# Head variance by one square, a VectorE sum and a GpSimd power, and the attention's second maximum moved

## What was changed

In the retention stage ScalarE squares a tile's 8 head rows with one instruction of 128x512 in place of eight with a sum each; VectorE sums the squares and scales them with epsilon (`variance`); GpSimd raises the result to the power -1/2; the root on ScalarE and the reciprocal on VectorE go. In the attention, TensorE waits for ScalarE's copies of the transposed groups before the whole of score map 1 and not before its last 256 columns alone, and VectorE takes the maximum of map 1 behind, not ahead of, the output's sum (third head) and the low part of the output (fourth head).

```diff
--- before.py
+++ after.py
@@ -256,7 +256,7 @@
             b_tab=32, gate_tanh=4, roped_ps=12, roped=12, d_tab=16,
             states_zero=1, tr_ps=NTILE, v_tok=NTILE, k_tok=NTILE, vw=NTILE, vw_fwd=NTILE, kv_ps=NTILE, state=NTILE - 1, kv_fwd=NTILE - 1,
             state_fwd=NTILE - 1,
-            sc_ps=NTILE, masked=NTILE, y_ps=NTILE, y_mid=NTILE, y_root=NTILE, y_norm=NTILE,
+            sc_ps=NTILE, masked=NTILE, y_ps=NTILE, y_mid=NTILE, y_sq=NTILE, y_var=NTILE, y_pow=NTILE, y_norm=NTILE,
             yt_ps=NTILE, yb_sum=NTILE, yb_hi=NTILE, yb_done=NTILE,
             a_tab=32, stk_tab=16, swapped=16 * 4 * (P // 16), cosed=12, rot=12, rot_hi=12, rot_lo=12, stk_ps=48, stk_act=36, stk_dve=12,
             a_ps=8, a_out=8, vt_ps=NTILE, vt_done=NTILE, g_tanh=2 * FPARTS[0], ffn_hi=2 * FPARTS[0], ffn_lo=2 * FPARTS[0],
@@ -990,11 +990,11 @@
                         pe.wait_ge(s("exps"), 2 * n + (c - 1) + before("exps"))
                     if shape is not None:
                         modulation_end(*shape)
+                    if c and NG == 3 and not (isinstance(r, int) and n < 2):
+
+                        pe.wait_ge(s("wt"), NG * n - NG + before("wt"))
                     for k0 in range(0, keys, 512):
                         k1 = min(k0 + 512, keys)
-                        if c and k0 == 1024 and not (isinstance(r, int) and n < 2):
-
-                            pe.wait_ge(s("wt"), NG * n - NG + before("wt"))
                         last = mm(slot(c)[:, k0:k1], Qst[:, 2 * h + c, bass.ds((t_first + r) * P, P)],
                                   Kst[:, 2 * h + c, k0:k1], start=True, stop=True)
                     last.then_inc(s("scores"), 1)
@@ -1772,11 +1772,10 @@
                     if n >= 2:
                         gated_hi(n - 2)
                     act.wait_ge(S["y_mid"], at("y_mid", l) + n + 1)
-                    for g in range(8):
-                        last = A(SW[:, g * 64:(g + 1) * 64], ysum[n % 2][:, g * 64:(g + 1) * 64], ACT.Square,
-                                 accum_out=st8[:, 2, g:g + 1])
-                    own.link(last)
-                    A(st8[:, 3, :], st8[:, 2, :], ACT.Sqrt, scale=1.0 / 64, bias=epsv[:, 0:1]).then_inc(S["y_root"], 1)
+                    if n:
+
+                        act.wait_ge(S["y_var"], at("y_var", l) + n)
+                    A(SW[:, 0:512], ysum[n % 2], ACT.Square).then_inc(S["y_sq"], 1)
                     for c in a_out_at(l, n, 1):
                         a_chunk_out(c)
                 for c in a_out_at(l, NTILE - tq, 0):
@@ -2179,11 +2178,11 @@
                             out_norm(r - 1)
                         if h or not first:
                             combine(*back(r, h, 1))
-                        maxima(r, h, 1)
                         if h == 2 and not first:
                             out_sum(r - 1)
                         if h == 3 and not first:
                             out_lo(r - 1)
+                        maxima(r, h, 1)
 
 
                 per = 4 + 8 + 1 + 2
@@ -2383,6 +2382,7 @@
                 tq = t0 // P
                 NQ = NTILE - tq
                 y8 = lambda n: ysum[n % 2].rearrange("p (g e) -> p g e", g=8)
+                s8 = SW[:, 0:512].rearrange("p (g e) -> p g e", g=8)
                 c8 = ycross.rearrange("p (g e) -> p g e", g=8)
                 b8 = lambda ap: ap.rearrange("p (g e) -> p g e", e=1).to_broadcast([P, 8, 64])
 
@@ -2420,10 +2420,14 @@
                     own.link(TS(st8[:, 1, :], st8[:, 0, :], 1.0 / 64, None, ALU.mult))
                     TT(y8(n), y8(n), b8(st8[:, 1, :]), ALU.subtract).then_inc(S["y_mid"], 1)
 
+                def variance(n):
+                    dve.wait_ge(S["y_sq"], at("y_sq", l) + n + 1)
+                    own.link(RED(st8[:, 2, :], s8, AX.X, ALU.add))
+                    TS(st8[:, 3, :], st8[:, 2, :], 1.0 / 64, 1e-6, ALU.mult, ALU.add).then_inc(S["y_var"], 1)
+
                 def normalise(n):
-                    dve.wait_ge(S["y_root"], at("y_root", l) + n + 1)
-                    own.link(nc.vector.reciprocal(st8[:, 1, :], st8[:, 3, :]))
-                    TT(y8(n), y8(n), b8(st8[:, 1, :]), ALU.mult).then_inc(S["y_norm"], 1)
+                    dve.wait_ge(S["y_pow"], at("y_pow", l) + n + 1)
+                    TT(y8(n), y8(n), b8(st8[:, 2, :]), ALU.mult).then_inc(S["y_norm"], 1)
 
                 def gated(n):
 
@@ -2453,6 +2457,8 @@
                     for v in (18, 19, 20):
                         if n == a_tile(l, v) + 1:
                             lo_part(u0 + v + 2, v % 2, KD)
+                    if 1 <= n <= NQ:
+                        variance(n - 1)
                     if n + tq + 1 < NTILE:
                         forward_state(n + tq + 1)
                     if n >= 2:
@@ -2687,6 +2693,10 @@
                         pool.wait_ge(S["kv_ps"], at("kv_ps", l) + i - 1)
                     TT(heads(vw_fwd[:, (i % 2) * 256:(i % 2) * 256 + 256]), heads(vtok[:, B_ORDER[i], :]), by_head(8, 0),
                        ALU.mult).then_inc(S["vw_fwd"], 1)
+
+                for n in range(NTILE - t0 // P):
+                    pool.wait_ge(S["y_var"], at("y_var", l) + n + 1)
+                    TT(st8[:, 2, :], st8[:, 3, :], nhalf[:, 0:1].to_broadcast([P, 8]), ALU.pow).then_inc(S["y_pow"], 1)
 
                 pool.wait_ge(S["a_tab"], at("a_tab", l) + 32)
                 for i, c0, c1 in rotary(l):
```

## What the kernel has to compute

```
def _diff_attend(q, k, v, lam):
    s = jnp.einsum('bhcqd,bhckd->bhcqk', q, k) * (A_DQK ** -0.5)
    p = jax.nn.softmax(s, axis=-1)                       # c = 0, 1: two score maps for each head
    w = p[:, :, 0] - lam * p[:, :, 1]
    return jnp.einsum('bhqk,bhkd->bhqd', w, v)           # 4 heads, then an RMS norm per head

def _head_layer_norm(y, dtype, eps=1e-6):                # retention: 4 heads x 2 directions, width 64
    mu = jnp.mean(y, axis=-1, keepdims=True)
    var = jnp.mean(jnp.square(y - mu), axis=-1, keepdims=True)
    return (y - mu) * lax.rsqrt(var + eps)

yB = silu(gF) * _head_layer_norm(yf) + silu(gB) * _head_layer_norm(flip(yb))
```

## Baseline

| | |
|---|---|
| median of 3 runs | 3159.22 us (3156.76 to 3162.3) |
| the profiled execution | 3156.76 us, span 3154.9 us |
| TensorE busy | 2883.1 us, 91% |
| VectorE busy | 1951.7 us, 62% |
| ScalarE busy | 1238.2 us, 39% |
| GpSimd busy | 561.6 us, 18% |
| TensorE's mean granted clock | 0.961 |

### Profiler output for the unedited kernel

How to read it: one execution, slowest core, us unless ns; L and a number is a source line. 1 busy time by engine, 2 the same in 40 slices (tenths; PEclk the granted TensorE clock), 3 DMA queues, 4 the chain that set the end, 5 groups by cost and what they waited for, 6 DMA issues and landing times.

```text
span 3154.9 us, 47187 instructions
## 1 busy us (share of the span) xinstructions
PE 2883.1 (91%) x17730; PEld 1617.4 (51%) x17730; DVE 1951.7 (62%) x2706; ACT 1238.2 (39%) x2368; POOL 561.6 (18%) x449
## 2 busy tenths in 40 slices
PE   5999887888899999999998899987889999999997
PEld 3555643554545556757755554544554434444443
DVE  5976786882575304626646686778864673374765
ACT  5212456773543213313324311447753542231332
POOL 0021010001318101202212004010003160121211
PEclk8999996999999999999999799999989999999998
DMA  5211111221143321111141311113322432111133
GB/s 211 74 41 36 36 46 70 86 78 67 55 147 133 107 87 41 41 41 50 45 147 41 143 44 41 44 42 112 109 79 80 137 103 76 51 56 52 54 140 115
DMA packets 69316, 248.95 MB, mean 79 GB/s; under 512 B 9248, under 2 KB 10016, under 8 KB 69152
## 3 DMA queue, kind: packets, MB, share of 16 engines
q1 hardware_dynamic: 68000, 241.44, 22.6%
q10 hardware_dynamic: 1152, 5.24, 0.4%
HBM read 221.75 MB, written 19.92 MB: 77 GB/s over the span
## 4 chain that ended last, share of the span: by engine, by line
PE 60%; issue 20%; DVE 11%; ACT 5%; DMA 2%; POOL 1%; SPq 0%; DVEq 0%; POOLq 0%; ACTq 0%
PE PS L801 38%; PE PS L970 16%; DVE wlo L1925 3%; PE PS L822 2%; DVE R L2102 1%; ACT whi L1418 1%; DVE R L2089 1%; PE PS L1175 1%; ACT SW L1776 1%; DMA R<-in_w_ada 1%; DMA stage<-in_w_gu 1%; ACT X L1535 1%; ACT R L1533 1%; DVE X L2378 1%; PE PS L1220 1%
## 5 line engine op out<-in xcount | busy, mean ns | idle before, releaser
L801 PE MATMUL PS<-R,whi 128*128 128x512 f16 (+1 forms) x4992 | 1359.2, 360 | 47.1 <-DVE wlo L1925 30.8
L801 PE MATMUL PS<-R,wlo 128*128 128x512 f16 (+1 forms) x2496 | 896.4, 359 | 0.0
L801 PEld LDWEIGHTS PS<-R,whi 128*128 128x128 f16 x4992 | 487.5, 99 | 550.8 <-issue 51.7
L970 PE MATMUL PS<-R,whi 128*128 128x256 f16 (+2 forms) x2352 | 510.2, 326 | 0.3 <-DVE wlo L1938 0.3
L1925 DVE SCALAR_TENSOR_TENSOR wlo<-stage,whi 128x1024 f16<-128x1024 f32 (+1 forms) x204 | 283.4, 1390 | 362.0 <-ACT whi L1418 361.1
L801 PEld LDWEIGHTS PS<-R,wlo 128*128 128x128 f16 x2496 | 246.2, 99 | 242.5 <-issue 10.7
L970 PE MATMUL PS<-R,wlo 128*128 128x256 f16 (+2 forms) x1176 | 319.1, 326 | 0.0
L970 PEld LDWEIGHTS PS<-R,whi 128*128 128x128 f16 x2352 | 230.1, 98 | 152.5 <-DVE wlo L1938 0.8
L1418 ACT ACTIVATE whi<-stage 128x1024 f16<-128x1024 f32 (+1 forms) x204 | 210.4, 1032 | 135.3 <-PE PS L801 85.0
L2128 DVE TENSOR_REDUCE tiny<-PS 128x1 f32<-128x1280 f32 (+1 forms) x144 | 197.1, 1369 | 37.4 <-PE PS L998 35.7
L1954 DVE TENSOR_TENSOR X<-X,PS 128x256 f32<-128x256 f32 (+2 forms) x294 | 150.8, 549 | 93.4 <-PE PS L970 93.2
(11 more groups left out here) (227 smaller groups left out, 3570.3 us busy)
## 6 DMA issues: line engine op xcount, KB each, us to landing
stage<-in_w_gu SPq DMA_DIRECT2D x120, 512.0 KB, 3.8
X<-in_w_ada SPq DMA_DIRECT2D x60, 512.0 KB, 3.3
stage<-in_w_down SPq DMA_DIRECT2D x48, 512.0 KB, 3.4
stage<-in_w_in SPq DMA_DIRECT2D x44, 512.0 KB, 3.3
stage<-in_w_out SPq DMA_DIRECT2D x32, 512.0 KB, 3.2
h_save<-R SPq DMA_DIRECT2D x24, 640.0 KB, 5.3
R<-h_save SPq DMA_DIRECT2D x24, 640.0 KB, 4.9
T<-in_w_ada SPq DMA_DIRECT2D x20, 512.0 KB, 3.6
```

The costliest lines, as they stand in the source:

```text
L801: last = mm(slot(into, t0, t1)[:, c0 - t0:c1 - t0], w[:, j, k, :], row, start=(k == 0 and q == 0), stop=(k == K - 1 and q == 2))
L970: last = mm(s_bank(nf, t, o, n), w[:, j, k0 + k, :], row, start=(k == 0 and x == 0), stop=(k == PAIRS - 1 and x == 2))
```

## Forecast, written ahead of the run

VectorE and ScalarE's chain together end a retention tile; VectorE is the attention's serial engine. Retention 13 us plus attention 9, 20 and 4 us make 46 us slower, less a little for overlap: 3200 us, range 3170 to 3224 us.

## On the chip

Change in run time: +0.56%.

The changed kernel takes 3178.81 us (median of 5 runs, 3177.44 to 3185.14) where the kernel before takes 3162.30 us (median of 5) beside it: ratio 1.0056, interval 1.0044 to 1.0068, 17.7 us by the ratio. The profiled execution has a span of 3174.1 us, 19.2 us over that of before. ScalarE's busy time fell from 1238.2 to 1204.1 us, VectorE's rose from 1951.7 to 1966.2 us and GpSimd's from 561.6 to 590.4 us; TensorE's stayed (2883.1 and 2880.1 us). None of these sums says where the time went.

What follows compares the result with a forecast made beforehand.

Steps and rivals of the forecast that it cites:

- both of its halves: Retention stage, 13 us slower; attention stage, 9, 20 and 4 us slower for three delays.
- the scores' wait: Attention: scores of map 1 wait as a whole, second maximum about 0.15 us later on 60 heads, 9 us.
- the low part: Attention, fourth head: the output's low part ahead of the maximum adds 0.3 us a tile, 4 us.
- the retention stages: Normalisation later by 0.5 us on twelve tiles and 1.2 us on six that split a weight, 13 us.
- the power: Retention: GpSimd power of 1.01 us, of which forward states and low part cover 0.9 us.
- the third head: Attention: VectorE idles for token-major matmuls before the output's sum, maximum follows; 1.4 us on 14 tiles, 20 us.
- a tile that also splits a weight: Retention: weight's low part has already used up VectorE's idle time, so 1.2 us lost on each of six tiles.
- The rival of the prediction: ScalarE alone sets the retention tile: 1.5 us off each of 18, attention shifts hidden, 3132 us; faster 0.09.

## Looking back

### Why the prediction had the direction right and the size wrong

The forecast was 3200 us, 41 us slower; measured were 3178.81 us, 17.7 us slower. The time lies in the range, and the sign and the stages are right, but the sum was more than twice too large in both of its halves. The terms that failed are 9 us for the scores' wait, which delayed no head but the third; 4 us for the low part, which the next head gave back; and 13 us for the retention stages, where the power was priced too low and what a freed ScalarE gives back was left out.

**The main cause.** The attention's two edits make nearly all of the loss: with them alone the kernel took 1.0051 of the time before (16.1 us), with the retention edit alone 1.0005 (1.6 us, interval from below zero to 4.4 us). And within the attention it is the third head: 8.29 us from one combine of VectorE to the next, against 6.99 us in the first layer and 7.10 us in the second. VectorE stands idle there for 1.24 us until TensorE has made the token-major matmuls that the output's sum reads, because the sum now stands ahead of a maximum whose scores are there earlier: with the scores' earlier wait alone that maximum waited only 0.39 us. With the order on VectorE changed alone the wait is 0.72 us and the head 7.78 us; with the scores' earlier wait alone the head is 7.46 us. At full clock a tile of four heads takes 24.65 us before, 25.15 us with the wait alone, 25.30 us with the order alone and 25.85 us with both.

**Right: the third head.** The prediction had VectorE idle behind the combine where it ran the maximum before, for 1.4 us on 14 tiles. Measured are 1.30 us a tile in the first layer and 1.19 us in the second, but only 0.79 and 0.68 us of them come with the new order alone; the rest needs the scores' later start beside it.

**Wrong: the scores' wait on 60 heads, 9 us.** It took the scores' later end, 0.4 us, for a delay of 0.15 us in every head. With this wait alone the fourth, first and second head kept their 5.58, 6.2 and 5.87 us; only the third lost, 0.48 us. And where the order is changed too, that half microsecond is part of what the third head lost in all, so the prediction counted it beside a term that held it already.

**Missing: what the first head gives back.** The prediction added 0.3 us a tile, 4 us in all, for VectorE's low part of the output in the fourth head, which now stands ahead of the maximum. Alone, the new order made that head 0.6 to 0.8 us longer and the next tile's first head 0.65 us shorter (5.52 us for 6.17 us). In the timeline of before the first head holds a wait of VectorE for TensorE's scores, between its two maxima:

```profile
591.53 1.49 DVE L2128 TENSOR_REDUCE tiny<-PS 128x1 f32<-128x1280 f32 x1
593.65 1.49 DVE L2128 TENSOR_REDUCE tiny<-PS 128x1 f32<-128x1280 f32 x1 [0.63 <-PE PS L998]
```

In the kernel after, the two run back to back:

```profile
654.75 2.89 DVE L2127 TENSOR_REDUCE tiny<-PS 128x1 f32<-128x1280 f32 x2
```

VectorE comes later, and TensorE has caught up by then. With the low part put back behind the maximum and the rest of the attention edits kept, the fourth head was 5.58 us and the first 6.2 us again, and the tile the same (25.93 us against 25.85 us). So the 4 us were nothing. In all 33 us were forecast for the attention, and 13.7 us are in the two profiles.

**Wrong: the retention stage, 13 us.** Between the two profiles the tiles of this stage lost 5.4 us in the first layer and gained 1.7 us in the second. Three sizes were off, and they pulled both ways. First, the power on GpSimd was taken at 1.01 us from a like one of 4 columns; the one of 8 columns took 1.63 us, VectorE waited 1.03 us for it, and a plain tile lost 1.03 us (7.51 to 8.54 us), not 0.5 us. With the retention edit alone and the sum of squares moved ahead of the gating on VectorE, the same instructions hid the power, a plain tile took 7.60 us, and the kernel took 3148.80 us beside 3159.11 us, 0.9958 of the time before: the wait for the power, and not VectorE's added work, is what those tiles lose. The Trainium skill's "GPSIMD Engine Reference" (3.1 Elementwise — side-by-side cycle accounting) gives about 2.6 cycles per element for an addition of two tensors. A power is another operation: its four more columns cost 0.62 us here, 155 ns a column, and the measurement decides. Second, a tile that also splits a weight was to lose 1.2 us. In the first layer one lost 0.2 us (9.47 to 9.67 us), one 0.7 us (9.08 to 9.77 us), and one 1.7 us (8.00 to 9.67 us) behind a tile that got 1.0 us shorter (9.51 to 8.54 us); in the second layer two kept their time within 0.1 us. VectorE had waited 1.38 to 1.73 us in four of these tiles for ScalarE to convert the weight, and ScalarE, rid of its squares, now converts it in time; one such split before and after:

```profile
404.51 1.23 DVE L1925 SCALAR_TENSOR_TENSOR wlo<-stage,whi 128x1024 f16<-128x1024 f32 x1 [1.38 <-ACT whi L1418]
```

```profile
405.79 1.22 DVE L1924 SCALAR_TENSOR_TENSOR wlo<-stage,whi 128x1024 f16<-128x1024 f32 x1
```

The prediction called that idle time used up and did not ask what a freed ScalarE brings forward. Third, one tile of the second layer took 14.19 us before, in which TensorE stood idle for ScalarE's copy of a projection; the timeline of before:

```profile
2084.43 1.01 PE L1175 MATMUL PS<-R,whi 128*128 128x512 f16 x2 [3.36 <-ACT R L1703]
```

and the windows of that tile, before and after (us; busy time of PE, PEld, DVE, ACT and POOL; granted clock; DMA share and GB/s):

```profile
2080.72:2094.91 14.19, 10.83 (x54) 5.88 (x53) 6.45 (x13) 4.33 (x21) 0.00 (x0) 0.76 0.09 24
```

```profile
2096.14:2105.83 9.69, 7.71 (x51) 4.96 (x52) 7.00 (x14) 2.67 (x5) 1.74 (x1) 1.00 0.15 43
```

After 3.36 us of idle time TensorE ran its matmuls at 1.2 GHz (1.01 us for two that take 0.59 us at 2.4 GHz later in the tile), a granted clock of 0.76 over the tile; with ScalarE free earlier the tile takes 9.69 us at 1.00, also with the retention edit alone. With attention edits alone it stayed at 12.9 to 14.3 us. That gives back 4.5 us, more than the second layer's other tiles lose.

**The rival of the prediction**, that ScalarE alone sets the retention tile and 1.5 us come off each, did not come about: the power on GpSimd took the place of ScalarE's squares in the chain.

**Open.** In the attention the granted clock fell in 6 of the 12 tiles of 128 queries looked at in the kernel before and in 10 of 12 with both attention edits. In the two profiles compared it costs the same, 0.64 us a tile on the mean (25.29 less 24.65 us before, 26.52 less 25.88 us after). But either attention edit alone had 4 tiles of 12, and the times with one edit (3.2 and 4.4 us) add up to less than with both (16.1 us), where the tiles at full clock add up. The intervals of the three times are wide (3.2 us at most 6.0, 4.4 us at most 7.6, 16.1 us at least 11.4), so little of the difference is certain. That the clock makes it is likely and not shown, since each count is one execution. The Trainium skill's "TensorE: Matmul & The Clock Gate" (HAM oscillation — how this bites in real kernels) tells of a clock that falls again and again when TensorE has to wait for data between bursts. The trace agrees only in part: there are idle times of 1.6 us ahead of the slower matmuls before and 1.8 us after, and a granted clock of 0.55 to 0.84 in the fourth head of such tiles over all runs, but tiles with the same idle time kept 1.00, so what tips the clock is not shown.

### What to carry to other kernels

When an instruction moves to another engine, price the hand-off by where its consumer stands: the power cost 1.03 us a tile behind little work and nothing behind 1.1 us more of it. On an engine that serves several others in order, work put ahead of a maximum or an evacuation has to have its own input ready; here the sum's input came behind the scores that the maximum was waiting for, and VectorE paid the wait. And delays do not simply add up: before adding a term for each head, look whether the next head holds a wait that swallows it, or whether another term holds it already.

### What the runs showed that was not expected

A GpSimd power on 128x4 elements took 1.01 us and on 128x8 elements 1.63 us: about 0.16 us a column between these two shapes. A second-layer attention stage of the same code took 208.6 us in the profile of the kernel before and 205.3 us with the retention edit alone, with two and no tiles below full clock. With the sum of squares moved ahead of the gating as well there were again none, and third heads of 6.98 us, so it may come with the retention edit and not by chance; two profiles do not decide it. A tile with a lower clock cost 0.8 to 1.9 us more than one without, as a mean of each kernel.
